# Moving four gate pieces of a streamed transformer block from steps 11 to 14 to steps 7 to 10

**Profiler page.** One profiled execution on the slowest core, in us unless ns is written; L12 is line 12 of the kernel. 1 busy time (PEld: TensorE's weight loads), 2 busy tenths in 40 slices (PEclk: granted clock), 3 DMA queues, 4 the chain that ended last, 5 costly groups with the idle time before them and its releaser, 6 DMA issues.

```text
span 344.5 us, 5164 instructions; the slowest of 8 cores (338.7 to 344.5 us)
## 1 busy us (share of the span) xinstructions
PE 318.0 (92%) x2028; PEld 274.7 (80%) x2028; DVE 223.8 (65%) x326; ACT 194.5 (56%) x273; POOL 147.0 (43%) x110
## 2 busy tenths in 40 slices
PE   7799899999988999999999999999999799899792
PEld 6578788889958978798898898888988688686582
DVE  0116998847998657854745567547188768856955
ACT  3116865928478857447646756565362744756523
POOL 1000300563907747345325504542560884289800
PEclk9969999999999999999999999999999989999988
DMA  7999499961669298951861673646616979283701
GB/s 200 317 326 324 187 299 292 313 235 54 178 256 319 69 331 268 320 205 74 274 230 54 219 262 144 220 126 239 218 63 223 316 207 303 58 302 109 287 0 61
DMA packets 11768, 73.04 MB, mean 212 GB/s; under 512 B 1568, under 2 KB 1696, under 8 KB 3552
## 3 DMA queue, kind: packets, MB, share of 16 engines
q1 hardware_dynamic: 11600, 72.18, 63.6%
q0 software_dynamic: 144, 0.52, 0.4%
HBM read 72.18 MB, written 0.52 MB: 211 GB/s over the span
## 4 chain that ended last, share of the span: by engine, by line
PE 63%; DVE 17%; DMA 8%; ACT 5%; issue 4%; POOL 2%; SPq 1%; DVEq 0%; ACTq 0%
PE psW L261 8%; PE psW L263 7%; PE psW L262 7%; DMA wraw<-in_stream 6%; PE psT L1359 5%; DVE wlo L586 3%; PE psW L1438 3%; PE psS L1616 2%; PE psS L1618 2%; PE psS L1614 2%; PE psS L1615 2%; PE psS L1617 2%; DMA wraw<-in_xk 2%; PE psO L263 2%; PE psO L262 2%
## 5 line engine op out<-in xcount | busy, mean ns | idle before, releaser
L586 POOL TENSOR_TENSOR wlo<-wraw,whi 128x512 fp32r<-128x512 f32 x96 | 136.5, 1456 | 131.6 <-ACT whi L685 131.6
L685 ACT ACTIVATE whi<-wraw 128x2048 fp32r<-128x2048 f32 x41 | 78.3, 1916 | 10.3 <-DMA wraw<-in_stream 9.4
L586 DVE TENSOR_TENSOR wlo<-wraw,whi 128x2048 fp32r<-128x2048 f32 x17 | 41.8, 2466 | 19.3 <-ACT whi L685 19.3
L953 DVE TENSOR_TENSOR ptL<-psT,ptH 128x512 fp32r<-128x512 f32 (+1 forms) x48 | 27.2, 594 | 22.4 <-ACT ptH L685 22.4
L261 PE MATMUL psW<-whi,hTH 128*128 128x512 f32 (+1 forms) x88 | 35.4, 403 | 3.5 <-POOL wlo L586 2.1
L685 ACT ACTIVATE ptH<-psT 128x512 fp32r<-128x512 f32 (+1 forms) x48 | 23.5, 525 | 23.6 <-PE psT L1359 23.6
L263 PE MATMUL psW<-whi,hTL 128*128 128x512 f32 (+1 forms) x88 | 34.2, 389 | 0.0
L262 PE MATMUL psW<-wlo,hTH 128*128 128x512 f32 (+1 forms) x88 | 34.1, 388 | 0.0
L1190 DVE TENSOR_REDUCE nmax<-psS 128x1 f32<-128x1280 f32 x16 | 23.8, 1489 | 12.9 <-PE psS L1618 12.9
L849 ACT ACTIVATE E<-psS,nmax 128x1280 f32<-128x1280 f32 x16 | 21.3, 1332 | 12.3 <-DVE nmax L1190 12.3
L1359 PE MATMUL psT<-ident,E 128*128 128x128 f32 x160 | 22.8, 273 | 1.5 <-DVE ptL L953 1.5
(11 more groups left out here) (246 smaller groups left out, 758.7 us busy)
## 6 DMA issues: line engine op xcount, KB each, us to landing
wraw<-in_stream SPq DMA_DIRECT2D x58, 1024.0 KB, 7.0
wraw<-in_xk SPq DMA_DIRECT2D x5, 1024.0 KB, 16.8
row<-in_rows SPq DMA_DIRECT2D x6, 256.0 KB, 7.8
wv<-in_wv SPq DMA_DIRECT2D x1, 1024.0 KB, 11.0
wkv<-in_wkv SPq DMA_DIRECT2D x1, 768.0 KB, 11.3
win<-in_win POOLq DMA_DIRECT2D x1, 512.0 KB, 6.5
gate<-in_gate_b SPq DMA_DIRECT2D x1, 512.0 KB, 10.9
xo<-in_xk SPq DMA_DIRECT2D x1, 512.0 KB, 7.2
```

The costliest lines, as they stand in the source:

```text
L586: last = engine.tensor_tensor(lo(p)[:, cols], raw(p)[:, cols], hi(p)[:, cols].bitcast(F32), ALU.subtract)
L685: return nc.scalar.activation(out, x, ACT.Copy, scale=scale)
L953: return tt(out, x, h.bitcast(F32), ALU.subtract)
```

**Starting point.**

| | us |
|---|---|
| median of 3 runs | 349.21 |
| lowest, highest run | 346.13, 350.33 |
| the profiled execution's own time | 346.25 |
| its span on the slowest core (core 4) | 344.5 |
| spans of the 8 cores | 338.7 to 344.5 |
| TensorE matmul busy | 318.0 (92%) |
| VectorE busy | 223.8 (65%) |
| ScalarE busy | 194.5 (56%) |
| GpSimd busy | 147.0 (43%) |
| 58 stream pieces, median from issue to landing | 7.0 |

**Task.**

```python
shift, scale, gate = split(silu(c) @ ada_w + ada_b, 3)         # one vector each
h = rms_norm(x, norm_g) * (1 + scale) + shift                  # the context: with its own scale, shift
u, g_pool, q_a, kv_a, g_mla, m_pool, m_mla = split(h @ w_in)
A = pool_mix(u)                                                # windows 2, 4, 8, 16
B = attention(q_a, kv_a)                                       # 16 heads, keys of x and of ctx
y_pool = (A * silu(g_pool)) @ w_proj_pool
y_mla  = (B * silu(g_mla)) @ w_proj_mla
y = (sigmoid(m_pool + b0) * y_pool + sigmoid(m_mla + b1) * y_mla) @ w_out
out = rms_norm(x + gate * y, final_g)
```

**Change tried.** Gate pieces 0 to 3 stand in the stream behind the units of steps 7 to 10 (pm 1, gm 2, mp 1, gm 3), where before they stood behind gm 3, pm 2, pm 3 and mm 0; their sums are taken by VectorE in steps 7 to 10, where before they were taken in steps 11 to 14. Which pieces the stream holds, and what is done with each, stays as it was. The load of the gate's bias, which stands ahead of gate piece 3, moves with it.

```diff
-GATE_AFTER = {("gm", 3): 0, ("pm", 2): 1, ("pm", 3): 2, ("mm", 0): 3}
-GATE_STEPS = (11, 12, 13, 14)
+GATE_AFTER = {("pm", 1): 0, ("gm", 2): 1, ("mp", 1): 2, ("gm", 3): 3}
+GATE_STEPS = (7, 8, 9, 10)
```

**Effect.** Run time went up by 0.95%.

The change made the kernel slower: 350.64 us (median of 4 runs, 350.05 to 352.94) against 348.61 us for the kernel before (median of 4 runs: a fourth, of 348.00 us, joined the three). The two medians are 2.0 us apart; the ratio of comparable runs is 1.0095, with a 95% interval of 1.0053 to 1.0136, about 3.3 us.

What follows compares the result with a forecast made beforehand. TensorE's matmuls were taken to bound steps 7 to 10; some 5 us saved in the late steps, some 1.5 us given back, net 3.5 to 4 us less: 345.6 us, from 342.5 to 349.5.

Steps and rivals of the forecast that it cites:

- TensorE bounds steps 7 to 10: Steps 7 to 10, where the gate work goes, are bound by TensorE's matmuls; it is busy all 13.00 us of step 8.
- The late steps give back some 5 us: Late steps lose their gate sums: 2.1 us of wait, about 1.7 of clock, most of 1.4 in step 15.
- The wait of 2.1 us for the split of mm 0: Step 13: matmuls wait for the split of mm 0's first piece, loaded only from 258.78; the 2.1 us counted as saved.
- ScalarE's splits come later, inside the slack: Steps 7 to 10: each unit's pieces start when the unit before is nearly over; splits come later, within the slack seen.
- The four megabytes fit as transfers: Steps 7 to 10: the moved gate loads fit, at 264 GB/s at the most.
- The sums cost 1.5 us, most of each fits an idle gap of VectorE: Steps 7 to 10: four sums of 2.6 to 4.1 us, mostly in a 2.96 us gap; 0.8 us lost in each of two.
- The way it would end slower: Late pieces hold ScalarE ahead of its exponent; TensorE stalls about 2 us in each of four steps, clock falls: about 353 us.

**Why the prediction was wrong.**

The prediction was 345.6 us, 3.5 to 4 us less than before: 5 us gained in the late steps (11 to 14 and the start of 15), 1.5 us lost in steps 7 to 10. Measured were 350.64 us, 3.3 us more by the ratio of 1.0095 (1.0053 to 1.0136): 3.7 us gained, 6.7 us lost.

The main cause: the weights are loaded through a ring of five places, a gate piece in it takes lead from the loads next behind it, and ScalarE's program puts the split of the late piece (into a high and a low part) ahead of the exponent. The first weight piece of unit mp 1, loaded from about 198 us before, is loaded from 213.4 us on, when the matmuls of pm 1 free its place, and lands 9.9 us later. ScalarE waits for it 5.7 to 8.4 us, by core, ahead of the turned (transposed) attention weights and the exponent of head 8; on the slowest core TensorE then waits 2.7 us and loses 1.7 us more to a granted clock of 0.90. With the gate pieces taken out of the ring, the same bytes still moved (three of the four pieces one unit later) and the sums kept, ScalarE waited for no load in steps 7 to 13, and steps 7 to 14 took 84.4 us in place of 88.7: 4.3 of the 6.7 us that the early steps had lost. The rest, 2.4 us, went when nearly all columns of the sums were left out too; with these left out first, and the places kept, the sums' part was 3.1 us and the place's 3.6.

Point by point:

- *TensorE bounds steps 7 to 10.* Right: with the gate pieces out of the ring and nearly all columns of the sums left out, they had their old lengths (9.87, 13.03, 10.66, 12.72 us) with no idle time on TensorE. So an input that comes there later than TensorE needs it costs time in full.
- *The late steps give back some 5 us.* Right in kind, too large: steps 11 to 14 went from 39.4 to 35.7 us, 3.7 us. The 5 us were read from the profile's slowest core, on which step 13 happened to take 11.1 us; on the other seven it took 7.5 to 9.1. The wait of 2.1 us for the split of mm 0 was at its largest there; on four cores there was none.
- *ScalarE's splits come later, inside the slack.* This is the step that failed: the loss in steps 7 to 10, put at 1.5 us, measured 6.7. It was seen that a unit's pieces would now start only when the unit before them is nearly over, but no time was put on it. The load ran beside that of a gate piece and of its own second half, and took 7.2 to 9.9 us by core, against a median of 7.0 over the kernel; due at about 215 us on ScalarE, it came at 223.3 on the slowest core. There is slack, but not enough: in a run without most of the gate's bytes a wait of 4.2 us cost step 8 nothing. With the exponent put ahead of the split the ratio fell from 1.0095 to 1.0013 (0.9973 to 1.0052), and step 8 from 15.8 to 13.2 us (median); some of that run's loss in steps 9 and 10 is its own, since the splits come later still.
- *The four megabytes fit as transfers.* Right with the loads' lead: the kernels with the gate outside the ring moved them without a wait for a load. Without the lead it is not so: with 1/16 of the gate bytes loaded and the place still held, ScalarE waited 4.2 to 5.9 us, on cores where it had waited 5.8 to 8.4, and the eight steps took 1.2 to 3.8 us less.
- *The sums cost 1.5 us, most of each fits an idle gap of VectorE.* Under-sized: with the gate pieces outside the ring the sums cost 2.4 us (84.4 against 82.0 with nearly all of their columns left out): 0.64 in step 7 and 1.9 in step 9, where a sum of 4.3 us and a low part of 2.3 us push the next turned weights back. In the changed kernel sums of 4.0 to 4.1 us and low parts of 3.4 us (2.3 without it) ran beside GpSimd's low part.
- *The way it would end slower*, late pieces that hold ScalarE ahead of its exponent, was the mechanism that came true, in part: its 8 us were for a stall in each of four steps, and stalls of that size came in steps 8 and 9 alone. It was given no chance of its own: its 353 us lie within 2% of the kernel before.

**What to carry to other kernels.**

In a ring of buffers a piece costs its place as well as its bytes: each extra piece takes one step of lead from each load that follows it within the length of the ring. Here two gate pieces came within five places ahead of the first piece of mp 1, and its load waited for a piece two places later. Before adding one, write down for the stretch which use frees the place of each load, add the time that a load takes in company (here 9.9 us, not the median of 7.0), and compare with the point in the waiting engine's program; where a wait for a load stands ahead of work on the critical path, its slack is that work's. Read a gain from several cores, not from the slowest alone: its worst step need not be slow on the others.

**What the runs showed of the hardware.**

VectorE and GpSimd hold each other up. A pair of 1024-column half sums took 2.6 us on VectorE alone, and 3.8 to 4.3 us beside GpSimd's low parts; a low part on GpSimd, 5.04 us alone, took 7.0 to 9.0 us. The same operation on 64 columns took 0.29 us alone, but 2.0 to 2.6 us for a pair beside GpSimd: a sixteenth of the work, but more than half of the time.

The Trainium skill ("SBUF — State Buffer", section "SBUF: two separate sides") says that VectorE instructions with two SBUF inputs and GpSimd instructions that read SBUF share one pair of ports, which whoever comes first holds for a whole instruction. The 0.29 us alone and the 2.0 to 2.6 us for a pair agree with that, since a wait for another's instruction need not shrink with one's own; no run here shows the wait apart from the work.

TensorE's clock fell after some of its waits. In the kernel after, on core 5, a wait of 2.67 us ended at 247.7. The matmuls that followed came 0.43 us apart and from about 251 on 0.23 (chain of waits, same core), the lower and the higher of its two levels, 1.2 and 2.4 GHz; the granted clock of the two stretches was 0.54 and 1.00 (windows, same core):

```profile
248.34 0.43 PE psW L261
...
251.10 0.24 PE psW L262
```

```profile
247.68:251.00 3.32, 3.32 (x10) 2.69 (x11) 2.59 (x4) 2.36 (x3) 0.38 (x1) 0.54 0.95 324
251.10:262.80 11.70, 11.70 (x77) 10.58 (x76) 6.67 (x7) 5.44 (x8) 6.82 (x5) 1.00 0.74 247
```

Waits of one length need not end alike. With ScalarE's exponent taken first, TensorE waited 2.39 us in step 9 on core 2 and on core 6. On core 2 the granted clock after it was 1.00, and step 10 took 12.74 us; on core 6 it was 0.82, and step 10 took 14.35 (windows from the end of the wait, of core 2 and core 6):

```profile
240.82:250.00 9.18, 9.18 (x55) 8.22 (x56) 5.95 (x7) 4.21 (x5) 3.39 (x3) 1.00 0.86 279
242.38:252.00 9.62, 9.62 (x46) 8.22 (x47) 5.95 (x7) 4.21 (x5) 3.83 (x4) 0.82 0.71 244
```

So a step's length after such a wait is not read from one core, and why the clock fell on the one and not on the other stays open.
